# A decoder layer on eight cores: attention scores three tiles ahead of the products with V

### What is the reference?

```python
DA_HEADS, DA_HEAD_DIM, DA_V_DIM = 8, 64, 128        # BATCH 4, SEQ 4096, D_MODEL 1024
def diff_attention(q, k, v, lam, lam_init, norm_g): # two maps m of q, k for each head
    s = jnp.einsum('bhmqd,bhmkd->bhmqk', qb, k) + bias[None, :, None]   # ALiBi bias, causal
    p = jax.nn.softmax(jnp.where(causal, s, -jnp.inf), axis=-1)
    a = p[:, :, 0] - lam_full * p[:, :, 1]
    o = jnp.einsum('bhqk,bhkd->bhqd', a, vf)
    o = head_rms(o) * (1.0 - lam_init)               # x * rsqrt(mean(x*x) + EPS)
```

### What does the change do?

The loop of TensorE issues the scores of tile T+3 instead of T+2 ahead of the products of tile T, with scores of tiles 0, 1 and 2 ahead of the loop. The exponentials rotate through four buffers, the fourth in the constant area that the attention stage doesn't use (`gbcB`). The PSUM pairs of the scores stay two, and so does the wait in `scores` for exponential T-2.

```diff
     Pb = [TA.take([128, 2, 512], BF16) for _ in range(3)]
+    Pb.append(gbcB[:, 0:512].bitcast(BF16).rearrange("p (a q) -> p a q", a=2))
...
-                    ins = e.matmul(oreg(a, u), lhsT=Pb[T % 3][:, a, u * 128:(u + 1) * 128], rhs=Vg[:, i, 0:129],
+                    ins = e.matmul(oreg(a, u), lhsT=Pb[T % 4][:, a, u * 128:(u + 1) * 128], rhs=Vg[:, i, 0:129],
...
         scores(0)
         scores(1)
+        scores(2)
...
-            if T + 2 < 640:
-                scores(T + 2)
+            if T + 3 < 640:
+                scores(T + 3)
             e.wait_ge(t_e.h, T + 1)
             products(T)
...
-                if T >= 3:
-                    e.wait_ge(t_av.h, T - 2)
-                t_e.on(e.activation(out=Pb[T % 3][:, :, c0:512], in_=psum[:, 2 * (T % 2):2 * (T % 2) + 2, c0:512],
+                if T >= 4:
+                    e.wait_ge(t_av.h, T - 3)
+                t_e.on(e.activation(out=Pb[T % 4][:, :, c0:512], in_=psum[:, 2 * (T % 2):2 * (T % 2) + 2, c0:512],
                                     func=AF.Exp, scale=0.125))
```

### Where does the old version spend its time?

How to read it: one execution, slowest core, us unless ns; L and a number is a source line. 1 busy time by engine, 2 the same in 40 slices (tenths; PEclk the granted TensorE clock), 3 DMA queues, 4 the chain that set the end, 5 groups by cost and what they waited for, 6 DMA issues and landing times.

```text
span 2155.5 us, 45810 instructions; the slowest of 8 cores (2145.9 to 2155.5 us)
## 1 busy us (share of the span) xinstructions
PE 1949.3 (90%) x15842; PEld 1222.2 (57%) x15842; DVE 938.7 (44%) x1849; ACT 1002.8 (47%) x1640; POOL 513.4 (24%) x831
## 2 busy tenths in 40 slices
PE   3689889884999999999999999999999899999996
PEld 3557667662676667666767676644444444444442
DVE  4668677774435353535353535222116221221225
ACT  4546556550666666666666666621223311111132
POOL 5535444352000000000000000122322423323241
PEclk9999999996999999999999999999999999999999
DMA  9700202004010101010101000434438322222002
GB/s 244 162 2 2 31 2 31 2 2 43 2 17 2 17 2 16 2 16 2 17 2 16 2 2 2 40 50 40 40 40 202 82 40 40 40 40 40 1 37 120
DMA packets 99852, 80.16 MB, mean 37 GB/s; under 512 B 71368, under 2 KB 82504, under 8 KB 99624
## 3 DMA queue, kind: packets, MB, share of 16 engines
q0 software_dynamic: 88864, 40.33, 16.0%
q1 hardware_dynamic: 10768, 36.91, 5.1%
HBM read 109.15 MB, written 8.39 MB: 55 GB/s over the span
## 4 chain that ended last, share of the span: by engine, by line
PE 69%; DVE 13%; issue 8%; ACT 4%; POOL 2%; DMA 2%; DVEq 1%; ACTq 0%; SPq 0%; POOLq 0%
PE psum L1368 10%; PE psum L1152 10%; PE psum L908 10%; PE psum L927 9%; PE psum L1380 8%; PE psum L948 5%; PE psum L940 5%; PE psum L490 3%; PE psum L477 3%; DVE big L686 2%; ACT big L999 2%; PE psum L513 2%; PE psum L1272 2%; DVE big L1038 1%; DMA big<-xl 1%
## 5 line engine op out<-in xcount | busy, mean ns | idle before, releaser
L999 ACT ACTIVATE big<-psum 128x1024 bf16<-128x1024 f32 (+3 forms) x640 | 550.7, 894 | 282.0 <-PE psum L911 152.3
L908 PE MATMUL psum<-big 128*128 128x512 bf16 (+3 forms) x1280 | 353.9, 347 | 36.4 <-ACT big L999 28.9
L927 PE MATMUL psum<-big 128*128 128x129 bf16 x4352 | 351.6, 220 | 0.8 <-DVE big L1023 0.4
L927 PEld LDWEIGHTS psum<-big 128*128 128x128 bf16 x4352 | 288.2, 98 | 105.3 <-issue 3.4
L1380 PE MATMUL psum<-big 128*128 128x512 bf16 x1024 | 223.1, 379 | 6.8 <-DVE big L1407 6.8
L1407 DVE TENSOR_TENSOR big<-psum,big 128x512 f32<-128x512 f32 x128 | 87.2, 690 | 323.0 <-PE psum L1380 322.8
L1368 PE MATMUL psum<-big 128*128 128x512 bf16 x1024 | 223.7, 381 | 0.0
L1152 PE MATMUL psum<-big 128*128 128x512 bf16 x1024 | 222.2, 379 | 0.0
L1391 ACT ACTIVATE big<-psum 128x512 f32<-128x512 f32 x128 | 76.3, 597 | 308.4 <-PE psum L1368 305.6
L948 PE MATMUL psum<-big 128*128 128x512 bf16 x768 | 183.0, 381 | 29.9 <-DMA big<-w_in 28.5
L865 POOL DMA_DIRECT2D big<-qaug x32 | 16.3, 509 | 739.5 <-PE psum L911 739.5
(11 more groups left out here) (154 smaller groups left out, 2450.2 us busy)
## 6 DMA issues: line engine op xcount, KB each, us to landing
big<-xl SPq DMA_DIRECT2D x48, 512.0 KB, 9.5
big<-w POOLq DMA_DIRECT2D x8, 2048.0 KB, 14.6
big<-w_in POOLq DMA_DIRECT2D x48, 256.0 KB, 6.0
out<-big SPq DMA_DIRECT2D x16, 512.0 KB, 2.7
big<-w_in POOLq DMA_DIRECT2D x8, 512.0 KB, 13.2
big<-vb SPq DMA_DIRECT2D x5, 512.0 KB, 5.6
big<-w_a POOLq DMA_DIRECT2D x8, 256.0 KB, 6.7
big<-w_m POOLq DMA_DIRECT2D x8, 256.0 KB, 7.2
```

The lines of the kernel that those rows point to most:

```text
L908: ins = e.matmul(bk[:, c0:512], lhsT=KTx[:, i * 128:(i + 1) * 128], rhs=QTx[:, m * 512 + c0:(m + 1) * 512], start=True, stop=True)
L927: ins = e.matmul(oreg(a, u), lhsT=Pb[T % 3][:, a, u * 128:(u + 1) * 128], rhs=Vg[:, i, 0:129], start=(i == 0 and (u == 0 or (u == 3 and a ...
L999: t_e.on(e.activation(out=Pb[T % 3][:, :, c0:512], in_=psum[:, 2 * (T % 2):2 * (T % 2) + 2, c0:512], func=AF.Exp, scale=0.125))
```

### How long did it take before?

| | us |
|---|---|
| time, median of 3 runs | 2156.54 (2154.46 to 2157.09) |
| profiled execution: its own time | 2156.66 |
| profiled execution: span of its slowest core | 2155.5 (cores 2145.9 to 2155.5) |
| PE busy | 1949.3 (90%) |
| ACT busy | 1002.8 (47%) |
| DVE busy | 938.7 (44%) |
| exponentials, L999, 640 | 550.7 |
| scores, L908, 1280 matmuls | 353.9 |
| products with V, L927, 4352 matmuls | 351.6 |

### What did the forecast say?

The prediction took TensorE as the attention stage's limit, its waits for exponentials only 28.9 us. Closings add 53 + 14 = 67 us, and 6 us at block changes meets about as much gained: 2222 us, range 2203 to 2238.

### Did it help?

New time over old: 1.0575, so slower.

| | before | after |
|---|---|---|
| time, median, us | 2156.69 | 2279.81 (2278.77 to 2281.66, 4 runs) |
| ratio | | 1.0575, 95% interval 1.0561 to 1.0588 |
| profiled execution: span, us | 2155.5 | 2279.2 (cores 2269.8 to 2279.2) |
| mean granted clock of the cores | 0.977 to 0.981 | 0.953 to 0.957 |

Medians are taken over all runs of a kernel, while the ratios and intervals leave out runs in which cores of a die were some per cent slower at a lower clock. The kernel before was run again beside the experiments, where its median was 2157.67 us (2157.18 us beside the last one).

A forecast was written before the change was run, and what follows sets the result against it.

The forecast's parts named there:

- two pairs of PSUM banks: Attention stage: scores of tile T+3 must wait for the exponential of T+1, so the lead isn't really longer.
- the products never waited: Attention stage: products never waited for their exponential; moving them back with a fourth buffer takes no wait away.
- The waits, forecast at 67 us: TensorE at ScalarE's closings: 23 with a projection, 53 us, plus 7 at tile 4, 14 us; together 67 us.
- 2.3 us of lost cover on each closing at tiles 12, 28 and 52: TensorE waits before the products (0.45 us) and projection (1.9 us), losing 2.3 us per closing; 23 closings, 53 us.
- 2.0 us at tile 4: Tile 4 of a head: scores moved ahead of the projection, with half-size products, cost 2.0 us; 7 closings, 14 us.
- The times that it read at tile 12: Before: products 771.47, projection 771.92, idle 0.97 us until 774.84; after: TensorE arrives near 771.04, stands until about 774.8.
- the small terms outside the closings: 31 block changes at perhaps 0.2 us each, 6 us lost, against about as much from shorter waits in steady stretches.
- The step that failed: TensorE's speed after the waits: Attention stage: the sum counts only lost waiting at closings and block changes, with no term for TensorE's clock.

### Why the prediction named the right cause and half the price

**What costs the time.** The main cause of the 123 us is that four times a head TensorE now meets scores that have to wait ahead of the projection that filled this wait before. They wait at ScalarE's `closing` of a finished block of 512 queries, ahead of the exponentials of tiles 4, 12, 28 and 52, where ScalarE holds an exponential back until VectorE has a sum of squares. Before, TensorE met the scores that need this exponential only after a tile's scores, its products and a projection. With the scores one tile further ahead it meets them first, and waits. It is shown from both sides: with the closing moved one tile later the changed kernel took 2155.0 us, the same as before (ratio 0.9989, 0.9978 to 1.0000); with the closing moved one tile earlier the kernel before took 2290.0 us in its one run, without any longer lead.

**A longer lead gives next to nothing.** The prediction said that two pairs of PSUM banks keep the lead of the exponentials where it was, and that the products never waited. That held (the waits view of the kernel before has one wait of 0.3 us for the products): with the closing out of the way the longer lead gave 2155.0 us against 2157.7, and the fourth buffer alone 2158.0.

**The waits, forecast at 67 us.** The prediction put 2.3 us of lost cover on each closing at tiles 12, 28 and 52, and 2.0 us at tile 4. (Its 2222 us is 1.5 us less than 2156.5 + 67, which changes nothing.) The term was too small. At tile 12 the wait rose from 0.97 to 3.67 us and at tile 28 from 0.70 to 3.35, so 2.7 each. This is the row at tile 28 of the kernel before:

```profile
796.44 0.59 PE L908 MATMUL psum<-big 128*128 128x512 bf16 x2 [0.70 <-ACT big L999]
```

The prediction had counted the products (0.45 us) and the projection (1.9 us) as lost cover and had left out one tile's scores (0.43 us). VectorE's sums begin when the last products of a block are done, and between these products and the waiting scores TensorE now issues one tile's scores less as well. The times that it read at tile 12 held the right size: an arrival 3.8 us ahead of 774.84, against a wait of 0.97 us, is 2.8 us more. Summed over the 31 closings in the timelines of both kernels, the waits rise from 23 to 104 us: 2.7 us at each of 23, 2.5 at each of the 7 at tile 4, and 1.4 at tile 52 of the last head. That is 81 us more, beside 82.1 us of added idle time in the profiles. So the small terms outside the closings, 6 us that the prediction set against as much gained, did nearly cancel. With only the projections put back in front of the waiting scores, the kernel took 2181.3 us.

**The step that failed: TensorE's speed after the waits.** The prediction priced the waits alone and let the work behind them run at its old speed: its sum has no term for the clock. But 28 of the 31 waits, of 2.5 to 4.8 us, come with a stretch in which the granted clock is 0.50, the lower of its two levels (1.2 in place of 2.4 GHz). The two matmuls of a tile's scores then take up to 1.01 us for 0.59. TensorE runs the same matmuls and is busy for 41.6 us more. When the waits were filled with matmuls that compute nothing useful, the stage's mean granted clock went from 0.94 to 1.00 and the time from 2279.8 to 2234.0 us, so this part is worth 46 us. The 77 us that are left of the 123 are waiting, near the 81 us counted in the timelines. So of the 56 us that the forecast of 67 us lacked, 10 to 14 are the mis-sized waits and 42 to 46 the clock. The Trainium skill, page "TensorE: Matmul & The Clock Gate", section "HAM oscillation — how this bites in real kernels", describes a kernel in which every wait of TensorE lowers the clock again and so the price is paid at every step of the loop; the trace here agrees at 28 of 31 closings.

**It could have been read before.** In the last head tile 52 has no projection, since there is no next head, so in the kernel before one closing already stood uncovered. Its timeline, and the stretches view of the same time:

```profile
1366.46 0.62 PE L927 MATMUL psum<-big 128*128 128x129 bf16 x8
1369.18 0.99 PE L908 MATMUL psum<-big 128*128 128x512 bf16 x2 [2.10 <-ACT big L999]
1369.96 1.07 PE L927 MATMUL psum<-big 128*128 128x129 bf16 x8
```

```profile
1369.00:1370.00 1.00, 0.81 (x3) 0.62 1.10 87
1370.00:1372.00 2.00, 2.00 (x14) 0.50 1.52 139
1372.00:1373.00 1.00, 1.00 (x9) 0.67 1.78 177
```

A wait of 2.10 us, then scores that take 0.99 us for 0.59, with the clock at 0.50. This is what the change does to nearly every closing, and these rows would have priced it. Clocks of 0.62, 0.50 and 0.67 over 1, 2 and 1 us lose about 1.7 us of work, and 31 times that is an estimate of 53 us, against 46 measured. It would have been a price and not a certainty, since another wait of the kernel before, 2.15 us at 557.68 us, has no fall of the clock with it.

### What carries over to other kernels?

When an instruction is moved ahead in an engine's order, ask what it waits for in the worst iteration, not in the common one, and which independent work it now stands in front of: a deeper lead takes cover away from a wait as easily as it hides one. Count the lost cover in both orders from the instruction that sets off the other engine's work, here a block's last products, to the instruction that waits. And where the wait on TensorE grows to some microseconds, price the work behind it at the slow clock too, from a row of the same trace that shows such a wait.

### What did the runs show of the hardware?

TensorE's clock fell with waits that are short beside a stage, but not with each, and the length of the wait alone doesn't tell. In the kernel before it fell with a wait of 2.10 us and not with one of 2.15 us. In the changed kernel it fell with all 24 waits of 3.35 us and more and with four of the seven at tile 4. The three others (2.62 us at 668.85 us, 2.46 us at 1044.34 and 1293.52 us) left it at 1.00, and one of the same 2.46 us, at 792.55 us, was followed by 0.50. What decides between them no run shows.

The fall can also come behind the first matmuls, so these alone don't tell either. After a wait in the changed kernel the scores took 0.59 us, and only the projection behind them was slow:

```profile
959.75 0.59 PE L909 MATMUL psum<-big 128*128 128x512 bf16 x2 [3.35 <-ACT big L1001]
960.18 0.61 PE L928 MATMUL psum<-big 128*128 128x129 bf16 x8
960.64 3.25 PE L949 MATMUL psum<-big 128*128 128x512 bf16 x8
```

From 961 to 964.4 us the granted clock is 0.50, and the projection takes 3.25 us instead of 1.90.

At the lower level a projection of eight matmuls of 512 columns looks like this, in the kernel before with the closing one tile earlier:

```profile
837.05 3.62 PE L948 MATMUL psum<-big 128*128 128x512 bf16 x8
840.46 0.72 PE L908 MATMUL psum<-big 128*128 128x512 bf16 x2
```

The starts lie 3.41 us apart for eight matmuls, or 0.426 us each. At full speed two matmuls of the scores take 0.43 us from start to start, or 0.215 us each. The Trainium skill, page "TensorE: Matmul & The Clock Gate", section "Wait — 56ns, not 53.3ns?", gives 426.7 and 215.7 ns from start to start for 512 columns at the two levels; the trace agrees with both.

And matmuls without a use paid for themselves: 344 more of them made the kernel 45.8 us faster.
